# When the next unit's four score tiles are made in prompt attention: at the first four items of a unit, or at every second one

## The chip, the core and the metric

The kernel runs on one core of one Trainium2 chip. The core has a matrix engine (TensorE, in the trace PE, with its weight loads as PEld), VectorE (DVE), ScalarE (ACT), GpSimd (POOL), SyncE (SP) and 16 DMA engines. Each engine works through its own queue in the order in which the program wrote it, and waits at semaphores for others. The metric is the device time of one execution in microseconds (us), the median of several runs.

## The reference

One step of a single-layer decoder, for a prompt of 1024 tokens (with 16 meta tokens put in front) and for eight running sequences of eight tokens. Besides the attention there is a pooling mixer, a gated merge and an MLP. The part that matters here is the prompt's attention, with 8 heads, 96 query and key features, 128 value features and 1040 keys:

```python
k = mla_keys(c_kv, k_r, w_uk, g_kn_nope, g_kn_rope)
v = jnp.einsum('btr,rhv->bthv', c_kv, w_uv)
s = jnp.einsum('bqhd,bkhd->bhqk', qi, k, preferred_element_type=jnp.float32) * SCALE
s = jnp.where(k_pos[None, :] <= q_pos[:, None], s, -jnp.inf)
p = jax.nn.softmax(s, axis=-1).astype(v.dtype)
o = jnp.einsum('bhqk,bkhv->bqhv', p, v)
```

All of it is float32. The kernel gets float32 accuracy from three products of rounded parts: each operand is split into a high part and the residual that is left, and high times high, high times low and low times high are added in PSUM.

## The kernel before

The program runs its stages one after the other: the sample group's projections and attention, the prompt's projections, the prompt's attention (`prompt_attention`, line 1082), merge, and the MLP. Only `prompt_attention` is touched. In the trace it lies at about 929 to 1158 us.

Its work is cut into 16 units, one for each head h and each half qc of the prompt's queries (lines 1097). Unit 2h holds queries 0 to 511 of head h, unit 2h + 1 queries 512 to 1023. For a unit there are two kinds of work.

Score tiles. A unit has four tiles of 128 queries. Tile t sees `seen[t]` keys: 144, 272, 400 and 528 for the tiles of an even unit, 656, 784, 912 and 1040 for those of an odd one. For a tile, TensorE makes the scores in PSUM (`score`, line 1314: three products per chunk, and one product that adds the mask), VectorE takes the negated maximum over the row (line 1298), ScalarE the exponential with the row's sum (line 1263), VectorE the reciprocal of the sum (line 1293), and POOL scales the row (line 1211). Scores have two places in PSUM, so tile s waits for the exponential of tile s - 2 (line 1322).

Items. A block item is one key tile kt of a unit: TensorE transposes the scaled probabilities of that key tile (line 1354), ScalarE copies them out of PSUM as the high part (line 1258), VectorE makes the residual (line 1308), and two items later TensorE multiplies with the values into PSUM bank 7 (line 1367, by `three_pass`, lines 103 to 105). A value item makes one key tile of the values of a pair of heads (line 1347, copied at line 1253); for the first pair the nine value items are a phase of their own before unit 0, for the later pairs they stand between the blocks of even units. Item n's transposes or products go to PSUM bank 5 or 6, so TensorE waits there for the residual of item n - 2 (line 1341).

The items of a unit: an odd unit has 9 blocks. An even unit has 5 blocks, and for heads 0, 2, 4 five value items between them (10 items: units 0, 4, 8), for heads 1, 3, 5 four (9 items: units 2, 6, 10), for heads 6 and 7 none (5 items: units 12 and 14).

One list, written ahead of time (lines 1122 to 1130), says in which order the items come and at which of them a score tile of the next unit is made (`tile_at`). All engines walk through that one list. TensorE at item n: the score tile if there is one, the item's transposes or value products, then the product of item n - 2. VectorE at item n: the reciprocal of the tile made at item n - 1, the maximum of the tile at item n, the item's residual. ScalarE at item n: three items after the last block of a unit the output copy (line 1244), then the item's copy, the exponential of the tile at item n, and the splits:

```python
nc.scalar.activation(scores_of(t, row_of(t)), scores_of(t), ACT.Exp, bias=ntop[:, s % NT:s % NT + 1],
                     accum_out=den[:, s % NT:s % NT + 1]).then_inc(S["exp"], 1)
if n in qk_split_at:
    split_qk(*qk_split_at[n])
```

`qk_split_at` (line 1136) puts the split of the next head's q at item 1 and of its k at item 3 of each even unit but the last. ScalarE makes the high parts (line 1228) and POOL the residuals (line 1196), ahead of the scaling of the same item. `w_split_at` (line 1137) puts the split of the value weights at item 7 of three stretches, the value items before unit 0, unit 3 and unit 7. The first block of a unit waits until POOL has scaled all four tiles (line 1352). The first product of a unit waits for the output copy of the unit before (line 1364). For the third and fourth pair of heads, the copy of a value waits until the last product that reads the values it overwrites is done (line 1252).

Of the kernel before, what the change touches and what calls it, by code (L numbers as in the profile page):

```python
# [1081 lines left out]
def prompt_attention(nc, A, C, ps, cTh, cTl, kT, oT):  # L1082
# [10 lines left out]
    NT = QC // P  # L1093
# [3 lines left out]
    units = [(h, qc) for h in range(H) for qc in range(SEQ // QC)]  # L1097
# [10 lines left out]
    def phase_items(u):  # L1108
        if u < 0:
            return [("value", 0, i) for i in range(NK)]  # L1110
        h, qc = units[u]
        blocks = [("block", u, kt) for kt in order_of(qc)]
        values = []
        if qc == 0 and h // 2 + 1 < H // 2:
            values = [("value", h // 2 + 1, i) for i in (range(5) if h % 2 == 0 else range(5, NK))]
        out = []
        while blocks or values:
            out += blocks[:1] + values[:1]
            blocks, values = blocks[1:], values[1:]
        return out  # L1120

    items, tile_at, phase_start = [], [], {}
    for u in range(-1, len(units)):
        todo = phase_items(u)
        phase_start[u] = len(items)
        apart = 2 if len(todo) >= 9 else 1
        for n, item in enumerate(todo):
            items.append(item)
            scored = u + 1 < len(units) and n % apart == 0 and n // apart < NT
            tile_at.append(NT * (u + 1) + n // apart if scored else None)  # L1130
    N = len(items)
    block_no = {n: i for i, n in enumerate(n for n in range(N) if items[n][0] == "block")}
    blocks_of = {u: [n for n in range(N) if items[n][0] == "block" and items[n][1] == u] for u in range(len(units))}
# [916 lines left out]
def program(nc, A, y):  # L2050
    with ExitStack() as whole:
# [42 lines left out]
        with ExitStack() as rest:  # L2094
# [3 lines left out]
            with ExitStack() as ctx:  # L2098
                sb, _sem = allocator(nc, ctx)
                cTh, cTl = sb("p_cTh", [P, 2, TP], F32R), sb("p_cTl", [P, 2, TP], F32R)  # L2100
                qT, kT = oT, sb("p_kT", [QK, H, TP])
                with ExitStack() as inner:
                    sbi, _sem = allocator(nc, inner)
                    wlh, wll = sbi("p_wlh", [P, KD, LAT], F32R), sbi("p_wll", [P, KD, LAT], F32R)
                    w_uq = sbi("p_w_uq", [P, 3, H * QK])
                    w_ukh, w_ukl = sbi("p_w_ukh", [P, 2, H * NOPE], F32R), sbi("p_w_ukl", [P, 2, H * NOPE], F32R)
                    qk, ckr = sbi("p_qk", [P, 2, 2, H, QK]), sbi("p_ckr", [P, 2, KV + ROPE])

                    wraw = qk[:, 0].rearrange("p a h d -> p (a h d)")[:, 0:2 * LAT].rearrange("p (k n) -> p k n", n=LAT)
                    w_uk = qk[:, 1].rearrange("p a h d -> p (a h d)")[:, 0:2 * H * NOPE].rearrange("p (k n) -> p k n", k=2)  # L2110
                    tiles = [(A["meta_tokens"], META, 9, 0, None, y["c_p"][0, 0:META, :], y["kr_p"][0, 0:META, :])]
                    for t in range(8):
                        a = META + P * t
                        tiles.append((xp[t], P, 1 + t, a, P * t, y["c_p"][0, a:a + P, :], y["kr_p"][0, a:a + P, :]))
                    front(nc, A, C, ps, "fp", tiles, wlh, wll, w_uq, w_uk, w_ukh, w_ukl, cTh, cTl, qT, kT, qk, ckr, wraw)
                prompt_attention(nc, A, C, ps, cTh, cTl, kT, oT)
# [49 lines left out]
```

## Time and profile before

| | us |
|---|---|
| three runs, median | 2344.14 |
| three runs, lowest and highest | 2335.55, 2345.89 |
| the profiled execution | 2344.24 |
| its span, from the first to the last instruction | 2342.4 |
| TensorE busy in the span | 2143.3 (91%) |
| VectorE, ScalarE, POOL busy | 1219.3, 860.3, 365.1 |

The profile records one execution. The time of an execution is a little more than the span. Shares of busy time are averages over all stages; prompt attention is about a tenth of the span. A row of the order of time gives the start, the length, the engine, the line, the operation and its tiles, and in brackets for how long the engine had been idle and which instruction released it.

### The profile page before, as it was taken

What the parts mean: (1) busy time and instruction counts of PE and PEld (TensorE: products, weight loads), DVE (VectorE), ACT (ScalarE), POOL (GpSimd) and SP (SyncE); (2) the same over time, 40 slices, a digit from 0 to 9 for tenths busy, and PEclk for the clock granted to TensorE, in tenths of its full rate; (3) what the DMA queues carried; (4) which work ended last, traced back from release to release, by engine and by line L of the source; (5) the groups of instructions that cost most, each with busy time, mean ns of one, the idle gap of its engine ahead of it and who ended that gap; (6) DMA issues with size and microseconds to landing.
All of it is one profiled execution on the core that took longest, in us unless ns stands there. A gap on an engine that the chain in (4) does not pass through costs nothing. (4 is left out here: it accounts for less than half of the span.)

```text
span 2342.4 us, 37265 instructions
## 1 busy us (share of the span) xinstructions
PE 2143.3 (91%) x12946; PEld 1958.8 (84%) x12946; DVE 1219.3 (52%) x2431; ACT 860.3 (37%) x1674; POOL 365.1 (16%) x411
## 2 busy tenths in 40 slices
PE   4799999999975896999689998999999999999998
PEld 2799999999974685888579998789999999989997
DVE  3477666667663566655454222454544444454444
ACT  3256666556642454666432111242211121122111
POOL 0114444444530000434100000000000000000000
PEclk8799999999986898999779999999999999999999
DMA  2232222222202100000131110511111111111102
GB/s 102 74 87 67 62 62 68 65 63 62 62 1 97 68 29 15 6 6 1 46 100 37 46 37 19 170 34 57 37 53 36 40 50 54 36 36 54 54 18 81
DMA packets 134329, 122.42 MB, mean 52 GB/s; under 512 B 47351, under 2 KB 119000, under 8 KB 134159
## 3 DMA queue, kind: packets, MB, share of 16 engines
q1 hardware_dynamic: 132167, 114.67, 16.5%
q0 software_dynamic: 2000, 5.73, 0.7%
q8 instruction: 84, 1.38, 0.2%
q14 instruction: 78, 0.64, 0.1%
HBM read 113.61 MB, written 6.00 MB: 51 GB/s over the span
## 5 line engine op out<-in xcount | busy, mean ns | idle before, releaser
L103 PE MATMUL ps<-mh,f_w1h 128*128 128x384 f32 (+1 forms) x768 | 250.6, 326 | 0.0
L105 PE MATMUL ps<-mh,f_w1l 128*128 128x384 f32 (+1 forms) x768 | 250.5, 326 | 0.0
L104 PE MATMUL ps<-ml,f_w1h 128*128 128x384 f32 (+1 forms) x768 | 250.3, 326 | 0.0
L825 ACT ACTIVATE sq<-ps 128x512 f32<-128x512 f32 x256 | 153.2, 598 | 237.4 <-PE ps L105 237.4
L1909 ACT ACTIVATE f_z<-ps 128x384 f32<-128x384 f32 (+1 forms) x96 | 45.6, 475 | 502.0 <-PE ps L105 502.0
L1954 DVE TENSOR_TENSOR oT<-oT,ps 128x512 f32<-128x512 f32 x256 | 171.7, 685 | 106.8 <-PE ps L105 106.8
L104 PE MATMUL ps<-f_late_l,f_late_h 128*128 128x512 f32 x512 | 199.9, 390 | 0.0
L105 PE MATMUL ps<-f_late_h,f_late_l 128*128 128x512 f32 x512 | 199.8, 390 | 0.0
L103 PE MATMUL ps<-f_late_h 128*128 128x512 f32 x512 | 199.3, 389 | 0.0
L1934 DVE TENSOR_TENSOR f_z<-f_z 128x384 f32<-128x384 f32 (+1 forms) x96 | 51.6, 537 | 253.7 <-ACT f_z L1909 253.7
L103 PE MATMUL ps<-wq,cTh 128*128 128x320 f32 x512 | 172.2, 336 | 2.1 <-DVE g_attn_b L889 2.1
L891 DVE TENSOR_REDUCE ss<-sq 128x8 f32<-128x512 f32 x256 | 173.0, 676 | 0.0
L105 PE MATMUL ps<-wq,cTl 128*128 128x320 f32 x512 | 160.7, 314 | 0.0
L104 PE MATMUL ps<-wq,cTh 128*128 128x320 f32 x512 | 160.5, 313 | 0.0
L889 DVE TENSOR_TENSOR g_attn_b<-ps,g_attn_b 128x64 f32<-128x64 f32 x256 | 57.0, 223 | 178.9 <-ACT sq L825 175.9
L103 PEld LDWEIGHTS ps<-mh,f_w1h 128*128 128x128 f32 x768 | 144.2, 188 | 1.9
L103 PE MATMUL ps<-w_late,cTh 128*128 128x256 f32 x512 | 145.7, 285 | 0.0
L104 PEld LDWEIGHTS ps<-ml,f_w1h 128*128 128x128 f32 x768 | 144.2, 188 | 1.8
L105 PE MATMUL ps<-w_late,cTl 128*128 128x256 f32 x512 | 145.6, 284 | 0.0
L104 PE MATMUL ps<-w_late,cTh 128*128 128x256 f32 x512 | 145.5, 284 | 0.0
L105 PEld LDWEIGHTS ps<-mh,f_w1l 128*128 128x128 f32 x768 | 144.1, 188 | 0.0
L1018 POOL TENSOR_TENSOR cl<-c_ring,ch 128x1024 fp32r<-128x1024 f32 x53 | 120.8, 2279 | 20.6 <-ACT ch L860 20.6
(404 smaller groups left out, 5199.8 us busy)
## 6 DMA issues: line engine op xcount, KB each, us to landing
c_ring<-in_cache_kv_latent SPq DMA_DIRECT2D x256, 128.0 KB, 2.0
f_raw<-in_w_ff SPq DMA_DIRECT2D x32, 1024.0 KB, 5.3
m_raw<-in_w_in SPq DMA_DIRECT2D x20, 512.0 KB, 4.0
kr_ring<-in_cache_k_rope SPq DMA_DIRECT2D x256, 16.0 KB, 1.8
fp_x<-in_x_prompt SPq DMA_DIRECT2D x8, 512.0 KB, 3.7
nx_x<-in_x_prompt SPq DMA_DIRECT2D x8, 512.0 KB, 4.4
f_raw<-in_w_o SPq DMA_DIRECT2D x16, 256.0 KB, 6.6
oT<-in_x_prompt POOLq DMA_DIRECT2D x8, 512.0 KB, 6.9
```

The source lines that it names most:

```text
L103: nc.tensor.matmul(out, lh, rh, start=first, stop=False)
L104: nc.tensor.matmul(out, lh, rl, start=False, stop=False)
L105: return nc.tensor.matmul(out, ll, rh, start=False, stop=last)
L825: nc.scalar.activation(sq[:, j % 2, :].rearrange("p (a n) -> p a n", a=2), ps[:, kn_bank(j):kn_bank(j) + 2, 0:HALF], ACT.Square).then_inc( ...
L889: nc.vector.tensor_tensor(summed[:, p1, j * HQ:(j + 1) * HQ], ps[:, kn_bank(j), HALF:HALF + HQ], rope[:, p1, j * HQ:(j + 1) * HQ], ALU.add ...
L891: nc.vector.tensor_reduce(ss[:, p1, j * H:(j + 1) * H], sq[:, j % 2, :].rearrange("p (h d) -> p h d", d=NOPE), AX.X, ALU.add).then_inc(S[" ...
L1018: nc.gpsimd.tensor_tensor(cl[:, (k - LAG + 1) % 2, :, 0:KV], c_ring[:, (k - LAG + 1) % RING, :, :], f32(ch[:, (k - LAG + 1) % 2, :, 0:KV]) ...
L1909: nc.scalar.activation(z[:, a, 0:w], ps[:, 2 * par + a, 0:w], ACT.Relu).then_inc(S["relu"], 1)
L1934: nc.vector.tensor_tensor(z[:, a, 0:w], z[:, a, 0:w], z[:, a, 0:w], ALU.mult).then_inc(S["z"], 1)
L1954: nc.vector.tensor_tensor(part, part, ps[:, bank, :], ALU.add).then_inc(S["y"], 1)
```

## The change

In the list of items, the spacing of the next unit's score tiles is taken out. Before, a unit with nine items or more (and the nine value items before unit 0) made a tile at its items 0, 2, 4 and 6, and a unit with five items at items 0 to 3. Now each makes them at items 0 to 3. Nothing else in the program is changed; every engine follows the new list.

```diff
         todo = phase_items(u)
         phase_start[u] = len(items)
-        apart = 2 if len(todo) >= 9 else 1
         for n, item in enumerate(todo):
             items.append(item)
-            scored = u + 1 < len(units) and n % apart == 0 and n // apart < NT
-            tile_at.append(NT * (u + 1) + n // apart if scored else None)
+            scored = u + 1 < len(units) and n < NT
+            tile_at.append(NT * (u + 1) + n if scored else None)
```

## Rows read from the trace of the kernel before

**Rows 1.** The page's first line: span and instructions.
```profile
span 2342.4 us, 37265 instructions
```

**Rows 2.** Busy time by unit: length; PE, PEld, DVE, ACT, POOL busy; clock; DMA.
```profile
945.56:959.36 13.80, 12.86 (x90) 11.95 (x89) 9.36 (x20) 9.37 (x21) 9.11 (x7) 1.00 0.06 19
...
970.26:983.53 13.27, 13.26 (x89) 11.97 (x88) 8.09 (x15) 8.70 (x18) 7.59 (x5) 1.00 0.00 1
983.53:995.91 12.38, 10.62 (x76) 9.36 (x75) 7.48 (x20) 7.62 (x23) 3.34 (x5) 1.00 0.00 1
...
1036.01:1049.89 13.88, 12.12 (x76) 10.48 (x75) 7.57 (x20) 7.71 (x23) 3.33 (x5) 0.88 0.01 2
1049.89:1065.83 15.94, 14.30 (x96) 13.10 (x94) 9.29 (x19) 9.69 (x21) 8.70 (x6) 1.00 0.00 1
...
sum 168.52, PE 156.76 PEld 141.51 DVE 100.75 ACT 104.22 POOL 67.57; mean PE 12.06 PEld 10.89 DVE 7.75 ACT 8.02 POOL 5.20
```

**Rows 3.** TensorE's waits, units 0 to 11: us in total, times, longest.
```profile
PE ps L1354 <- POOL pa_prob L1211: 3.8, 3, 1.3
PE ps L1354 <- DVE pa_pl L1308: 2.9, 6, 0.5
PE ps L103 <- DVE pa_vl L1308: 2.8, 3, 0.9
PE ps L103 <- ACT oT L1244: 1.4, 2, 0.7
```

**Rows 4.** Order of time in unit 8, TensorE and one ScalarE row.
```profile
1053.50 0.38 ACT L1253 ACTIVATE pa_vh<-ps 128x256 fp32r<-128x256 f32 x1 [0.62 <-PE ps L105]
...
1055.36 0.50 PE L103 MATMUL ps<-pa_ph,pa_vh 128*128 128x512 f32 x1 [0.71 <-ACT oT L1244]
...
1059.67 0.40 PE L103 MATMUL ps<-pa_kh,pa_qh 96*128 96x512 f32 x1
...
1061.75 0.43 PE L103 MATMUL ps<-pa_ph,pa_vh 128*128 128x400 f32 x1
...
1062.38 0.28 PE L103 MATMUL ps<-pa_w_h,p_cTh 128*128 128x256 f32 x1
...
1063.25 0.33 PE L1354 MATMUL ps<-ident,rope 128*128 128x128 f32 x1
...
1065.02 0.39 PE L103 MATMUL ps<-pa_w_h,p_cTh 128*128 128x256 f32 x1 [0.93 <-DVE pa_vl L1308]
```

**Rows 5.** Order of time in unit 12, which already makes tiles at items 0 to 3.
```profile
1102.37 0.32 PE L103 MATMUL ps<-pa_kh,pa_qh 96*128 96x328 f32 x1
...
1108.53 0.58 ACT L1244 ACTIVATE oT<-ps 128x512 f32<-128x512 f32 x1
...
1113.28 1.13 ACT L1263 ACTIVATE pa_prob<-ps,pa_ntop 128x1040 f32<-128x1040 f32 x1 [0.69 <-DVE pa_ntop L1298]
...
1114.40 1.06 ACT L1228 ACTIVATE pa_kh<-p_kT 96x1040 fp32r<-96x1040 f32 x1
...
1115.36 0.38 ACT L1258 ACTIVATE pa_ph<-ps 128x272 fp32r<-128x272 f32 x1
...
1115.77 0.44 DVE L1308 TENSOR_TENSOR pa_pl<-ps,pa_ph 128x272 fp32r<-128x272 f32 x1 [1.07 <-ACT pa_ph L1258]
...
1117.89 1.14 POOL L1211 TENSOR_SCALAR pa_prob<-pa_prob,pa_rden 128x1040 f32<-128x1040 f32 x1
1118.01 0.46 PE L103 MATMUL ps<-pa_kh,pa_qh 96*128 96x144 f32 x1 [4.57 <-issue]
```

**Rows 6.** Order of time: the first transposes of unit 3.
```profile
985.41 0.74 PE L1354 MATMUL ps<-ident,pa_prob 128*128 128x128 f32 x5 [1.28 <-POOL pa_prob L1211]
```

**Rows 7.** Busy time and clock around the starts of units 7 and 13.
```profile
1036.00:1038.00 2.00, 0.72 (x7) 0.61 (x7) 1.14 (x4) 0.85 (x4) 1.13 (x1) 1.00 0.00 0
...
1122.00:1124.00 2.00, 2.00 (x10) 1.81 (x10) 0.44 (x1) 0.95 (x3) 0.17 (x1) 0.50 0.00 0
```

**Rows 8.** Order of time in unit 9: its last exponential.
```profile
1074.64 0.70 ACT L1263 ACTIVATE pa_prob<-ps,pa_ntop 128x528 f32<-128x528 f32 x1
```

## The prediction

> **What bounds the kernel now.** I read the page's first line, then busy time by stretches, then TensorE's waits, then single units in order of time. The program spans 2342.4 us [rows 1]; the profiled execution took 2344.24 us, so 1.84 us lie around the span, and it is 0.10 us above the median of 2344.14. Everything below is added to 2344.24. The change touches only prompt attention: the nine value items (from 933.85 us), units 0 to 11 (to 1102.37) and unit 13. Units 12 and 14 have five items and already make a tile at each of the first four.
>
> In the thirteen changed stretches up to 1102.37 TensorE is busy 156.76 of 168.52 us [rows 2]: 11.8 us idle. Its named waits in units 0 to 11 add up to 3.8 + 2.9 + 2.8 + 1.4 = 10.9 us [rows 3]. TensorE sets the pace there, and earlier scores can give back some 11 us at most, 0.5% of the run; a loss has no such ceiling.
>
> The same line gives weight loads 141.51 of 168.52 us [rows 2]. The Trainium skill's "Perfetto Trace Analysis", section "Identifying the Most-Contended Engine", says that matmul busy time is a poor measure of TensorE's headroom and the share of weight loads a good one; by that, 27.0 us could be had, a best case of 2317 us. I stay with the waits [rows 3], since only a wait that ends earlier can be moved by this edit; no run so far shows the other.
>
> **The change part by part.** No instruction is added or removed: four score tiles, maxima, exponentials and scalings per unit, the same transposes and products, no DMA changed. What moves is a unit's second to fourth tile, from items 2, 4, 6 to items 1, 2, 3. The splits of the next head's q and k stay at items 1 and 3 of the even units. ScalarE takes an item in order: copy, exponential, split. Before, a split fell between two exponentials; now each is queued straight behind one.
>
> *Even units (0, 2, 4, 6, 8, 10; the tiles made are 656 to 1040 wide).* The trace already holds this pattern: unit 12 makes the same tiles at items 0 to 3 with both splits. Counted from its first score at 1102.37, ScalarE starts the output copy of the unit before at +6.16, the exponential of the widest tile at +10.91, the split of k at +12.03, and only then the copy of item 4 at +12.99 [rows 5]. The chain is serial: the maximum of a tile waits on VectorE for the reciprocal that needs the exponential before, and the next exponential waits for that maximum.
>
> After the four tiles a changed unit has five or six light items. Item 6's transposes wait for item 4's residual: copy at +12.99, residual 0.4 to 0.6 later and 0.44 long for 272 columns, somewhat more for 400 [rows 5], so about +14.2. TensorE would be there at about +12.1: the first product waits for the output copy, to about +6.8, takes 0.8, then the widest score and two transposes 2.1 (1059.67 to 1061.75), a value product 0.7 [rows 4], transposes and a short product 0.8, a wait of 0.4 for item 3's residual, a value product 0.7. A stall of 2.1 us.
>
> - Units 2, 6, 10 (9 items): from +14.2 come two transposes, 0.25 (five take 0.74, [rows 6]), a product 0.63 (1061.75 to 1062.38), a value 0.7 and transposes with a short product 0.7 [rows 4], the next unit's first score 0.60 (985.41 - 983.53 less its wait, [rows 2, 6]): its first transposes at +17.1. POOL's scaling of the widest tile is queued behind the 2.4 us subtraction of k and ends at +16.66 [rows 5]: hidden by 0.4, and beyond that each microsecond on POOL counts whole. Before, those transposes came at 985.41 - 970.26 = +15.15, after 1.28 us of waiting for that scaling [rows 2, 6]. +1.9 each, 5.7.
> - Units 4, 8 (10 items): the first new value may be copied only after the last product of the unit before; its copy waited 0.62 us already [rows 4]. The second tile's exponential now stands behind that copy, so the chain runs 0.8 later and item 6 starts at +15.0. Then 0.25 + 0.63 + 0.7 + 0.7, a wait of 0.4 for item 7's residual, the last value 0.8 (1065.02 to 1065.83): the next unit starts at +18.5, before at 15.94 [rows 2]. +2.5 each, 5.0. The old waits of 0.93 and 0.71 [rows 4] are inside both counts.
> - Unit 0 (10 items): no products or output copy of a unit before, so its widest score starts some 2.2 earlier and item 6 at about +12.2; unit 1 comes 3.4 later, at +15.6 where it was 13.80 [rows 2]. +1.8.
>
> *Odd units (1 to 11, 13; tiles 144 to 528 wide).* The last exponential, 0.70 and its accumulator [rows 8], moves from item 6 to item 3; item 4's copy and residual of some 0.6 each follow it and item 6's transposes wait 0.7. Before, the next unit's first score covered that. In exchange the third tile fills a wait of 0.5 near the front (six such, 2.9 us, [rows 3]). Net +0.2 for units 1, 5, 9. After a 9-item unit the output copy falls on item 2, now behind the second exponential, and the first product waits for it: +0.9 for units 3, 7, 11; +0.5 for unit 13, which starts at the low clock and is slower on TensorE. Sum 3.8.
>
> *The value items before unit 0.* Items 4 to 8 stand alone now. One product takes 0.7, the copy (0.38, [rows 4]), the residual behind it and their hops about 1.1, so three items wait 0.4 to 0.5, and two waits that were 0.7 together go. +0.7.
>
> Sum 12.5 + 3.8 + 0.7 = 17.0 us.
>
> *The clock.* In unit 7 the mean granted clock was 0.88: it had fallen to the lower level (1.2 of 2.4 GHz) after a stretch with TensorE busy 0.72 of 2 us [rows 2, 7]. Unit 7 took 13.88 us, its twin unit 3 12.38 at 1.00 [rows 2], so one fall costs 1.5. The same 1.28 us wait stood in units 2, 6 and 10 (3.8 us, [rows 3]), and the clock fell once. The new stall is 2.1 us with 0.4 just ahead of it. From below: no fall, and the old one gone, -1.5; from above: six, 9.0. I take three less the old one, rounded up, 3.0, as the stall is longer than the wait that did it once in three.
>
> Forecast 2344.24 + 17.0 + 3.0 = 2364.2, said as 2364.
>
> **The rivals.**
>
> *Absorbed.* The light items have slack that my order of events undercounts, or the tiles stay as far apart as now because each score waits for the exponential two tiles before. For it: TensorE's work is the same. Against: unit 12 makes the tiles densely and TensorE is idle 4.57 us behind them [rows 5]. If half of the stalls go: 2344.24 + 8.5 = 2353; if all, 2344.
>
> *Faster.* One mechanism, the deadline of the tiles. The waits for the scaling (3.8 us) and the three of 0.93 for a value's residual (2.8) exist because the last tile is made at item 6 [rows 3]; made at item 3, they go, and the old clock fall of 1.5 with them: 2344.24 - 8.1 = 2336. It decides only if item 4's copy leaves ScalarE when TensorE needs its residual, 2.1 us earlier than in unit 12; from there the sign turns. Against it stand 12.03 us of ScalarE's queue before that copy [rows 5].
>
> *Clock falls everywhere.* Each even unit drops to the low clock after its stall, and it lasts as after unit 12, where it was still 0.50 at 1122 to 1124 us, four microseconds after TensorE took up work again [rows 5, 7]. Six at 1.5, and three of them twice as long, 13.5, less the old one: 2344.24 + 17.0 + 12.0 = 2373.
>
> **How the numbers follow.** Forecast 0.58 (2357 to 2368), clock everywhere 0.15 (2368 to 2380), absorbed 0.22 (2344 to 2357), faster 0.05. About 0.5%, 11.7 us, is what a measurement of this kernel can tell from no change. The forecast and the clock case are slower by more: 0.73. Absorbed, and 0.03 of the faster case, lie within: 0.25. To be faster by more, below 2332.5, all 11 us of waits must go and a clock fall too, or TensorE must close up between its instructions: 0.02. (The headroom of 27 us by weight loads, the rule of "Perfetto Trace Analysis" above, would be that second way, down to 2317; the waits bear it out so little that it holds half of the 0.02.) The range leaves out the top of the clock case, the lower half of absorbed, and faster: 2350 to 2376.
>
> **What would show it.** Right: in even units ScalarE's split of k starts some 12 us after the unit's first score, and TensorE's transposes at item 6 wait about 2 us for a residual; the 1.28 us waits for POOL are gone and the 0.93 us waits down to 0.4; even units are 1.8 to 2.5 longer; more stretches at clock 0.50 than unit 7's. Wrong: even units as long as now, item 6 without a wait, or a POOL wait larger than now at the next unit's first transposes. Nothing outside 933 to 1138 us should change.

## The result, and the profile after

The changed kernel takes 2365.92 us (median; 2362.34 to 2366.77), the kernel before 2339.96 (2335.55 to 2345.89): ratio 1.0106, 95% interval 1.0076 to 1.0137, slower. Forecast were 2364 us and slower. The profiled execution took 2366.77 us, 22.5 more than the one of before (2344.24), and its span is 2365.0.

The order of units is the same; the line numbers behind the change are lower by one. Busy time by unit, after (length; PE, PEld, DVE, ACT, POOL busy; clock; DMA): the value items, then units 0, 2, 3, 4, 6, 8, 10 and the sum up to the start of unit 12.

```profile
935.43:947.87 12.44, 11.72 (x74) 10.64 (x74) 5.97 (x17) 6.74 (x18) 2.18 (x4) 0.86 0.08 22
947.87:964.63 16.76, 14.41 (x90) 13.44 (x89) 9.16 (x20) 9.77 (x21) 8.60 (x6) 0.90 0.05 16
...
975.60:993.36 17.76, 15.00 (x89) 13.36 (x88) 8.75 (x17) 9.57 (x21) 8.60 (x6) 0.91 0.00 1
993.36:1005.35 11.99, 11.02 (x75) 9.48 (x74) 7.07 (x18) 7.22 (x20) 2.18 (x4) 0.99 0.00 1
1005.35:1024.74 19.39, 15.88 (x95) 14.74 (x94) 9.43 (x19) 9.56 (x21) 8.61 (x6) 0.91 0.04 14
...
1035.71:1052.03 16.32, 13.56 (x90) 12.25 (x88) 8.35 (x17) 9.32 (x21) 8.21 (x6) 1.00 0.00 0
...
1063.99:1083.60 19.61, 16.10 (x95) 14.81 (x94) 9.42 (x19) 9.55 (x21) 8.59 (x6) 0.91 0.00 1
...
1094.57:1111.91 17.34, 14.58 (x90) 13.07 (x88) 8.75 (x17) 9.58 (x21) 8.62 (x6) 0.94 0.00 1
...
sum 188.89, PE 166.42 PEld 148.92 DVE 100.89 ACT 107.43 POOL 66.90; mean PE 12.80 PEld 11.46 DVE 7.76 ACT 8.26 POOL 5.15
```

The same stretches took 168.52 us [rows 2], so 20.4 of the 22.5 us are here. Of the rest 1.6 lie ahead of the first score (935.43 against 933.85), in stages that were not changed, and 0.5 in unit 13 (14.49 for 14.01). That first score starts anywhere from 929.86 to 935.45 us in the ten traces of this case, though no run changes what lies ahead of it; so what follows compares these stretches and not whole spans. Unit 0 took 13.80 us, unit 2 13.27, unit 4 (as unit 8) 15.94 [rows 2]: the even units grew by 3 to 4.5 us, and the mean granted clock is below 1.00 in five of the six; only unit 6 has none of it. Weight loads rose with the time too (141.51 to 148.92): 88 of them took 12.25 us in unit 6 at a clock of 1.00, and 13.36 in unit 2 at 0.91.

TensorE's waits in units 0 to 11 after (us in total, times, longest):

```profile
PE ps L1353 <- DVE pa_pl L1307: 12.6, 12, 1.9
PE ps L103 <- ACT oT L1243: 6.6, 8, 1.4
PE ps L103 <- DVE pa_vl L1307: 1.8, 7, 0.3
```

The waits for POOL's scaling (3.8 us, [rows 3]) are gone, and those for a value's residual fell from 2.8 to 1.8. In their place the waits for a block's residual rose from 2.9 to 12.6 and those for the output copy from 1.4 to 6.6. That sum went from 10.9 to 21.0 us, which is about half of the 20.4 us. TensorE's busy time rose by as much, 166.42 us for 156.76, with the low clock in it. Where they sit is seen in the order of time of unit 8 after, which starts at 1063.99:

```profile
1069.96 1.05 ACT L1227 ACTIVATE pa_qh<-oT 96x1024 fp32r<-96x1024 f32 x1
...
1070.90 0.58 ACT L1243 ACTIVATE oT<-ps 128x512 f32<-128x512 f32 x1
...
1071.54 0.51 PE L103 MATMUL ps<-pa_ph,pa_vh 128*128 128x512 f32 x1 [1.43 <-ACT oT L1243]
...
1075.68 1.13 ACT L1262 ACTIVATE pa_prob<-ps,pa_ntop 128x1040 f32<-128x1040 f32 x1
...
1076.80 1.06 ACT L1227 ACTIVATE pa_kh<-p_kT 96x1040 fp32r<-96x1040 f32 x1
...
1077.76 0.49 ACT L1257 ACTIVATE pa_ph<-ps 128x400 fp32r<-128x400 f32 x1
...
1078.28 0.57 DVE L1307 TENSOR_TENSOR pa_pl<-ps,pa_ph 128x400 fp32r<-128x400 f32 x1 [1.18 <-ACT pa_ph L1257]
...
1078.90 0.67 PE L1353 MATMUL ps<-ident,pa_prob 128*128 128x128 f32 x2 [1.82 <-DVE pa_pl L1307]
```

Read it from the last row back: TensorE waits 1.82 us for the residual of item 4, VectorE waits for ScalarE's copy of that item, and ScalarE does the copy only after the widest exponential (1075.68) and the split of k (1076.80). The split starts 12.81 us after the unit's first score and item 6 at +14.91; forecast for units 4 and 8 were 12.03 + 0.8 and +15.0. The output copy behind the split of q, and TensorE's 1.43 us wait for it, are rows 1 to 3.

### The profile page after: what moved, and what is told of

Read it like the earlier page. It is cut to its first block and busy times, and to the rows that moved or that the text cites. A ratio compares the mean times of both kernels' runs of the same rounds, so it can differ in the third digit from the quotient of the medians.

```text
span 2365.0 us, 37265 instructions
## 1 busy us (share of the span) xinstructions
PE 2151.9 (91%) x12946; PEld 1967.3 (83%) x12946; DVE 1219.5 (52%) x2431; ACT 863.9 (37%) x1674; POOL 363.9 (15%) x411
## 3 DMA queue, kind: packets, MB, share of 16 engines
q1 hardware_dynamic: 132167, 114.67, 16.5%
q8 instruction: 84, 1.38, 0.3%
```

## The experiments

Each ratio is to the kernel before as it was timed alongside: a median of 2342.33 us for the first four runs (the two halves, the filled stall, the splits moved), of 2342.31 us for the four after them. "The thirteen stretches" are the value items and units 0 to 11 of a run's trace, from the first score to that of unit 12: 168.52 us before, 188.89 in the changed kernel.

**Only the even units, only the odd ones.** The spacing is taken out where the condition says so (first run, shown against the changed kernel: `u % 2 == 1` keeps it, so that even units alone are dense; second run: `u % 2 == 0` keeps it, so that the value items and odd units alone are dense).

```diff
-            scored = u + 1 < len(units) and n < NT
-            tile_at.append(NT * (u + 1) + n if scored else None)
+            apart = 2 if u % 2 == 1 and len(todo) >= 9 else 1
+            scored = u + 1 < len(units) and n % apart == 0 and n // apart < NT
+            tile_at.append(NT * (u + 1) + n // apart if scored else None)
```

> Half of the change: tiles at items 0 to 3 in even units only; the value items and the odd units keep every second item. Theory (sum by parts: even units 12.5, clock falls behind their stalls 3 to 6): nearly all of the loss, 16 to 21 us, 2356 to 2361 (ratio 1.007 to 1.009). Rival (odd units lose as much as even ones, since TensorE is fullest there): about half, 10 to 13 us, ratio 1.004 to 1.0055.

> The other half: tiles at items 0 to 3 in the value items and in odd units; even units keep every second item. Theory: 0.7 + 3.8 = 4.5 us by the sum, and since odd units alone after a unit with a spaced list start with their tiles' waits unchanged, 1 to 5 us: 2341 to 2345 (ratio 1.0005 to 1.002). Rival: 10 to 13 us, ratio 1.004 to 1.0055.

Even units alone: 2358.70 us, ratio 1.0074 (1.0053 to 1.0095). Odd ones alone: 2344.98 us, 1.0012 (0.9999 to 1.0024). Both as the sum by parts had it; the rival of two like halves falls. Units 0, 2 and 4 with even units dense, then units 6 and 10:

```profile
945.08:961.31 16.23, 14.07 (x90) 13.26 (x89) 9.17 (x20) 9.78 (x21) 9.08 (x7) 0.92 0.05 16
972.53:988.85 16.32, 13.56 (x90) 12.24 (x88) 8.35 (x17) 9.32 (x21) 8.22 (x6) 1.00 0.00 1
999.89:1018.26 18.37, 14.55 (x95) 13.26 (x94) 9.37 (x19) 9.52 (x21) 8.65 (x6) 1.00 0.05 15
```

```profile
1029.15:1046.81 17.66, 14.90 (x90) 13.22 (x88) 8.75 (x17) 9.58 (x21) 8.61 (x6) 0.92 0.00 0
...
1087.23:1104.93 17.70, 14.94 (x89) 13.28 (x88) 8.75 (x17) 9.57 (x21) 8.62 (x6) 0.92 0.00 1
```

Most of the loss is there: the thirteen stretches take 182.73 us, 14.2 of the 20.4 us more; with the odd units alone they take 170.78, 2.3 more. The units that kept the clock at 1.00 (2, 4 and 8) are 1.0 to 1.4 us shorter than in the changed kernel (17.76, 19.39 and 19.61 there). TensorE's wait at item 6 was the same in all six units of both kernels (1.82 to 1.90 us), but the clock fell behind it in units 0, 6 and 10 here and in units 0, 2, 4, 8 and 10 there. So the same stall does not always take the clock along.

**The clock by itself.** Eight products that nobody reads fill the stall; TensorE has more work than in the changed kernel.

```diff
+    fill_at = {phase_start[u] + 6 for u in range(0, len(units), 2) if len(phase_items(u)) >= 9}
...
+                    if n in fill_at:
+                        pe.wait_ge(S["exp"], NT * (p + 1) + 3)
+                        for _ in range(8):
+                            nc.tensor.matmul(flat[:, 0:384], cTh[:, 0, 0:P], cTh[:, 1, 0:384], start=True, stop=True)
                     if n >= 2:
                         pe.wait_ge(S["lo"], n - 1)
```

> The changed kernel, with eight products of 384 columns (about 1.4 us, into a PSUM place that nobody reads) on TensorE ahead of its wait at item 6 of units 0 to 10 that are even. The order of everything else stays. Theory (clock falls are a term of their own, behind stalls of 1.8 us): the wait at item 6 shrinks to some 0.4 us, nothing else moves, the granted clock stays at 1.00 in most of the five units in which it fell, and the time falls by 3 to 7 us to about 2360 (ratio 1.007 to 1.009). Rival (the stalls alone cost, the clock falls lie in light stretches and cost nothing): no change, ratio 1.010 to 1.011. A second rival (the clock falls all the same, because of the light items): no change and five falls.

2359.82 us, ratio 1.0075 (1.0054 to 1.0095): some 6 us less than the changed kernel with more work. The intervals of the two ratios overlap, but the thirteen stretches agree: 182.43 us for 188.89. Units 0, 2, 3 and 4 of this run:

```profile
942.29:957.76 15.47, 14.44 (x98) 13.36 (x97) 9.12 (x20) 9.70 (x21) 8.61 (x6) 1.00 0.05 17
...
968.75:985.06 16.31, 14.94 (x98) 13.50 (x96) 8.35 (x17) 9.30 (x21) 8.21 (x6) 1.00 0.00 1
985.06:997.03 11.97, 11.00 (x75) 9.39 (x75) 7.30 (x19) 7.42 (x20) 2.60 (x5) 1.00 0.00 1
997.03:1015.39 18.36, 15.93 (x103) 14.51 (x102) 9.34 (x19) 9.50 (x21) 8.62 (x6) 1.00 0.05 15
```

The clock stays at 1.00 in all of units 0 to 11. This run is also a clean ruler for both terms: units 0 to 4 without any fall, beside the same units of the changed kernel with it.

**The splits taken out of ScalarE's queue.** They go to items 5 and 7 of the stretch ahead of an even unit, where ScalarE has no exponential left to make.

```diff
-    qk_split_at = {phase_start[2 * h] + 1 + 2 * k: (h + 1, k) for h in range(H - 1) for k in range(2)}
+    qk_split_at = {phase_start[2 * h - 1] + 5 + 2 * k if h < 6 else phase_start[2 * h] + 1 + 2 * k: (h + 1, k) for h in range(H - 1) for k in range(2)}
```

> The changed kernel, with the splits of the next head's q and k taken out of units 0, 2, 4, 6, 8 and 10 (items 1 and 3) and put at items 5 and 7 of the stretch before (the value items or the odd unit ahead of it); unit 12 keeps its own. Theory (ScalarE's queue sets the stall: output copy, exponentials and item 4's copy stand behind a split of about 0.95 us each): the copy of item 4 comes at about +11.2 instead of +13.1 after an even unit's first score, TensorE's wait at item 6 falls from 1.82 to about 1.1, the wait for the output copy goes, each even unit is 1.0 to 1.9 us shorter, at most one or two clock falls are left of five, odd units are 0.3 longer. Ratio to the kernel before about 1.000 to 1.004 (2340 to 2350 us). Rival (the tiles are too dense for their two places in PSUM: a score waits for the exponential two tiles before, whatever ScalarE does between): the ratio stays at 1.009 to 1.011.

2356.41 us, ratio 1.0056 (1.0035 to 1.0077): between the two theories, a miss. The part that was aimed at came out, 0.86 to 0.87 us for the wait at item 6 against 1.82. Unit 2 was 1.9 us shorter than in the run that filled the stall (14.42 for 16.31), but unit 4 only 0.5 (17.83 for 18.36), and unit 0 was 4.2 longer (19.69 for 15.47, with a mean clock of 0.83). The order of time at the start of unit 0 in this run shows why:

```profile
949.12 2.92 DVE L1283 TENSOR_TENSOR pa_w_l<-pa_w_raw,pa_w_h 128x512 fp32r<-128x512 f32 x1 [1.05 <-ACT pa_w_h L1231]
```

```profile
949.08 2.42 POOL L1195 TENSOR_TENSOR pa_kl<-p_kT,pa_kh 96x1040 fp32r<-96x1040 f32 x1
```

VectorE's subtraction for the value weights, due at item 7 of just those stretches that come before units 0, 4 and 8, starts with POOL's subtraction of k and lasts 2.92 us. All of VectorE's work for the unit is queued behind it, and behind that TensorE. The next run moves only that:

```diff
-    w_split_at = {phase_start[4 * (p - 1) - 1] + 7: p for p in range(1, H // 2)}
+    w_split_at = {phase_start[4 * (p - 1) - 1] + 4: p for p in range(1, H // 2)}
```

> As the run with the splits moved ahead, and the split of the value weights at item 4 instead of item 7 of the value items, unit 3 and unit 7, so that VectorE's subtraction of the weights (two operands in SBUF) no longer runs beside POOL's subtraction of k. In the run before, that VectorE instruction took 2.5 to 2.9 us instead of 0.69, and units 0, 4 and 8, which start behind it, lost 1.5 us and more (unit 0 also a clock fall). Theory (the ScalarE queue makes the stall; the miss of that run was this collision): the subtraction is back at 0.7, units 0, 4 and 8 are 1.5 to 4 us shorter, sum 6 to 9 us: ratio 1.001 to 1.003 (2344 to 2349 us). Rival (the rest of the loss is the density of the tiles in PSUM): ratio stays at 1.005 to 1.006.

2347.67 us, ratio 1.0024 (1.0014 to 1.0034), as expected; unit 0 gained more than the 1.5 to 4 us expected of it, unit 4 a little less (5.16 and 1.38). The subtraction of the value weights, first with the collision, then without (ns: least, median, most):

```profile
L1283 DVE TENSOR_TENSOR pa_w_l<-pa_w_raw,pa_w_h x4: 674/2500/2924, 935.2 to 1060.8; 128x512 fp32r<-128x512 f32 x4
```

```profile
L1283 DVE TENSOR_TENSOR pa_w_l<-pa_w_raw,pa_w_h x4: 676/682/708, 932.4 to 1047.9; 128x512 fp32r<-128x512 f32 x4
```

And the first units in the run without it, units 0, 2 and 4:

```profile
945.53:960.06 14.53, 13.03 (x90) 12.09 (x89) 8.40 (x19) 8.14 (x19) 7.28 (x6) 1.00 0.00 1
971.06:985.51 14.45, 13.32 (x89) 12.19 (x88) 8.29 (x17) 7.94 (x20) 6.35 (x6) 1.00 0.00 1
997.55:1014.00 16.45, 14.51 (x96) 13.23 (x94) 9.01 (x18) 8.00 (x19) 6.33 (x6) 1.00 0.00 1
```

So with the tiles as dense as in the changed kernel, units 2 and 4 are 1.9 us shorter than in the run without clock falls (16.31, 18.36), and no clock falls. That PSUM's two places for scores are what makes dense tiles slow is out as the main cause: the density is the same, and of the 20.4 us in the thirteen stretches 4.0 are left (172.54). What is left in even units, about 0.5 to 1.2 us each over [rows 2], goes with the wait of 0.87 us at item 6 that remains in five of six (0.93 in unit 0).

**Which placing is best.** The same moves (unit 12's splits too) with the spaced tiles of before and the split of the value weights at item 3; with dense tiles and that split at item 4; and spaced as in the first, with the even units' tiles at items 0, 2, 3 and 5 (shown against the kernel before, without the moved splits).

```diff
-        apart = 2 if len(todo) >= 9 else 1
+        places = (0, 1, 2, 3) if len(todo) < 9 else (0, 2, 3, 5) if u % 2 == 0 else (0, 2, 4, 6)
...
+            scored = u + 1 < len(units) and n in places
+            tile_at.append(NT * (u + 1) + places.index(n) if scored else None)
```

> The kernel before, tiles at every second item, with all splits of q and k moved to items 5 and 7 of the stretch ahead (unit 12's too) and the split of the value weights to item 3. Theory: the waits for the output copy behind a split (1.4 us in all, and 1.0 in unit 12) go, unit 12's wait of 4.57 us falls to about 2.6 as in unit 14, which has no splits, and the low clock behind it is shorter: 4 to 8 us faster than before, ratio 0.9965 to 0.9985. Rival: the splits in the odd units, where TensorE is fullest, cost what they save: ratio 0.999 to 1.001.

> The changed kernel (tiles at items 0 to 3) with all splits moved ahead, unit 12's too, and the split of the value weights at item 4. Theory: 3 to 5 us below the run that leaves unit 12's splits in place, ratio 1.000 to 1.002, and still slower than the spaced tiles with the same splits, by 4 to 8 us, since the serial chain of four maxima and exponentials alone keeps item 4's copy until +11. Rival (without the splits the earlier tiles pay, since the waits for POOL's scaling and at the units' ends go): faster than the spaced one.

> As the spaced kernel with the splits moved ahead, but the tiles of even units of 9 or 10 items at items 0, 2, 3 and 5 instead of 0, 2, 4 and 6. Theory: the wait for POOL's scaling at the end of the 9-item units (1.28 us, three times) goes, since the last tile is made 1.3 us sooner; a wait of up to 0.9 for a residual comes in its place at item 8: 0 to 4 us below the spaced one with the same splits. Rival: the waits only change their place: within 1 us of it.

Spaced: 2334.76 us, ratio 0.9970 (0.9958 to 0.9981), as expected. Dense: 2344.11 us, 1.0007 (0.9997 to 1.0018), no change from before, and 9 us behind the spaced one, somewhat more than the 4 to 8 expected. Items 0, 2, 3, 5: 2331.39 us, 0.9955 (0.9942 to 0.9968), as expected, and the lowest median of all kernels here; its interval overlaps that of the spaced one, and that it is faster rests on the thirteen stretches, 163.08 us for 165.49.

The dense and the spaced run have the splits of q and k at the same places and that of the value weights one item apart, so between them the density stands nearly alone: 172.60 us for 165.49 in the thirteen stretches, 7.1 us. With the splits in the queue it was 20.4. So about two thirds of the loss was what the splits did behind the tiles, clock falls included, and one third the density itself. Whether that third is the chain of maxima and exponentials or PSUM's two places no run here separates.

Waits of TensorE from the first score of unit 0 on, spaced, then at items 0, 2, 3, 5:

```profile
PE ps L1354 <- POOL pa_prob L1211: 9.3, 6, 2.6
PE ps L1354 <- DVE pa_pl L1308: 2.9, 6, 0.5
PE ps L103 <- DVE pa_vl L1308: 2.8, 3, 0.9
```

```profile
PE ps L1354 <- DVE pa_pl L1308: 5.6, 12, 0.5
PE ps L1354 <- POOL pa_prob L1211: 5.5, 3, 2.6
PE ps L103 <- DVE pa_vl L1308: 1.2, 7, 0.2
```

The waits for POOL's scaling went from six to three, for new waits of at most 0.5: the deadline that the faster rival spoke of is real, but a move of one item meets it. Against the kernel before, the fastest kernel gains 5.4 us in the thirteen stretches (163.08 for 168.52), and about as much in unit 12, to which the splits' place matters most. Unit 12 took 15.64 us from its first score to unit 13's (1102.37 to 1118.01, [rows 5]) and took this here, first spaced, then at items 0, 2, 3, 5:

```profile
1097.44:1107.42 9.98, 9.93 (x62) 9.05 (x61) 6.43 (x12) 5.50 (x13) 5.55 (x5) 1.00 0.00 0
```

```profile
1098.39:1108.39 10.00, 9.95 (x62) 9.05 (x61) 6.43 (x12) 5.52 (x13) 5.54 (x5) 1.00 0.01 2
```

In place of the 4.57 us at its end [rows 5] TensorE waits 2.23 us for POOL's scaling in unit 13, which took 14.45 and 14.30 us where it was 14.01.

## Why the prediction was right

*The template.* That unit 12 already was the changed pattern carried the sum. The order of events taken from it held to a tenth: split of k at 12.0 + 0.8 forecast and 12.81 found, item 6 at +15.0 and +14.91. One sign was set too narrowly: units 2, 6 and 10 were to be 1.8 to 2.5 us longer and grew by 3.0 without any clock fall (unit 6, 16.32 for 13.28). The forecast counted to the first transposes of the next unit, which in turn lost its wait for POOL and got shorter (11.97 for 12.38 in unit 3).

*The terms without the clock,* from the run that fills the stall, against [rows 2]: unit 0 +1.67 (forecast 1.8); units 2 and 3 together 28.28 for 25.65, +2.63 (1.9 + 0.9); unit 4 18.36 for 15.94, +2.42 (2.5). From the changed kernel: the value items +0.73 (0.7); units 1, 5, 9 +0.1 (0.2). With three pairs like units 2 and 3 and two units like unit 4 that is 0.73 + 1.67 + 7.89 + 4.84 + 0.3 = 15.4 us for what the sum put at 16.5 (17.0 less unit 13). Unit 13 came out as forecast, +0.48 for 0.5, but with the same items it took 13.16 to 14.49 us in five runs, so that says little.

*The clock.* Mis-sized: five falls in this execution, not three. Beside the run without any they cost 1.29 us in unit 0, 1.47 in units 2 and 3 together (29.75 for 28.28), 1.03 and 1.25 in units 4 and 8, and 1.47 in units 10 and 11: 6.5. Less the old fall of 1.5, 5.0 instead of 3.0. Price and sign were right; how often a stall of 1.8 us brings a fall was a guess from a wait that did it once in three. The runs do not settle that number either: with even units alone dense, the same stall brought three falls in six, and the old wait of 1.27 us brought none in three both with odd units alone dense and in the spaced run with the splits moved. 15.4 + 5.0 is the 20.4 us of the traces (both parts are differences of the same traces, so they must add up). Two errors, -1.1 and +2.0, partly cancel in the 2364: that it came within 2 us of 2365.92 is in part luck.

*The stall at item 6* was 1.82 to 1.85 us, not 2.1, and the wait at item 5 0.26, not 0.4. The working's own terms put TensorE at item 6 at +12.3, not the +12.1 it names (6.8 + 0.8 + 2.1 + 0.7 + 0.8 + 0.4 + 0.7), which would have made the stall 1.9. That TensorE's waits for the output copy would grow to 6.6 us stood in the working only as the time at which the first product starts.

*The rivals.* Absorbed: no, 15.4 of the 16.5 us came. Faster: its waits for POOL did go, 3.8 us, and the 0.93 us waits for a value's residual, as its mechanism says, though shorter ones kept that sum at 1.8 of 2.8 us. But the point from which it decides was missed by the 1.8 us of the stall; without the splits in the queue the dense kernel is level with the kernel before, and still behind the spaced one with the same splits. Clock falls everywhere: almost, five of six in this execution, though each cost 1.0 to 1.5 us and none twice that. The headroom of 27 us by weight loads was not seen: in the stretches that it was read from, the best version here is 5.4 us faster than before, within the 11 us of waits; that says nothing on what other changes could reach.

*Not settled.* Why unit 6 alone kept its clock in the changed kernel, with a wait at item 6 of 1.82 us like the others, and units 2, 4 and 8 with even units alone dense, no run here shows. Nor were the two splits moved one at a time.

## What to carry to other kernels

Work that is wanted earlier is not free to move earlier: where several engines share one list, a tile belongs to the queue of each engine that touches it, and four tiles in a row there become one serial chain with whatever else was queued between. Look in the trace for a place where the new pattern already stands, here a unit that was too short to be spaced, and take the times from there. And count a stall on TensorE twice, once for its length and once for the clock that it may take along: where the clock fell behind 1.8 us of waiting, that cost 1.0 to 1.5 us more.

## What the runs showed of the hardware

- A VectorE subtraction with both operands in SBUF took 0.68 us alone and 2.50 to 2.92 us in the three places where POOL's subtraction (2.42 us) ran beside it, each time ending 0.54 or 0.55 us after POOL's, while VectorE's instructions that read PSUM kept their length beside POOL: the residual of 400 columns took 0.57 us at 1078.28 with POOL busy on k from 1077.94 for 2.39 us, and 0.57 us at 1063.09 with POOL idle (changed kernel). The Trainium skill's "SBUF — State Buffer", section "Terms", has VectorE and GpSimd share one pair of SBUF ports under an exclusive lock, so that the loser waits for the whole instruction; the 2.92 us fit that, 0.68 plus nearly all of POOL's 2.42.
- TensorE idle for 1.8 us, with short waits around it, brought the granted clock to the lower level in five of six units of the changed kernel, and in three of six with even units alone dense; products that nobody reads, in the same place, kept it at 1.00 in all six and made the kernel 6 us faster.
